# The third mixer's orders on VectorE and ScalarE are rearranged, and the compression weights are fetched at another point

### What does this kernel compute?

```python
def mlstm_mixer(h, w_in, conv_w, conv_b, w_q, w_k, w_v, w_if, b_if, ln_w, skip, w_out):
    x_in, z = jnp.split(h @ w_in, 2, axis=-1)
...
    x_conv = jax.nn.silu(conv + conv_b)
...
    hh = mlstm_chunkwise(heads(q) * ML_DH ** -0.5, heads(k), heads(v),
                         i_pre.transpose(0, 2, 1), jax.nn.log_sigmoid(f_pre).transpose(0, 2, 1))
    mu = hh.mean(-1, keepdims=True)
    var = jnp.mean(jnp.square(hh - mu), axis=-1, keepdims=True)
    hn = ((hh - mu) * lax.rsqrt(var + LN_EPS)).transpose(0, 2, 1, 3).reshape(B, S, ML_INNER)
    hn = hn.astype(h.dtype) * ln_w
    return ((hn + skip * x_conv) * jax.nn.silu(z)) @ w_out
...
    def compress(t, pe, w1, w2):
...
        return jax.nn.silu(flat @ w1) @ w2
```

### Which lines change?

In the mixer's head loop VectorE does `decays(0)` before it takes gate chunk 2; every `gate_chunks` (a low part, then a take) is parted into `gate_weights` and `take_gate`, takes come ahead of most low parts, and `add_skip` of heads 0 and 1 stands directly behind the decays of heads 2 and 3, that of head 2 ahead of chunk 12. On ScalarE four splits stand between the first and the second decay, `normalise` is parted into its squares, table load and scaling, the loads of the square-root table for heads 1 and 2 stand directly behind the decays of heads 2 and 3, and splits stand between the squares and the scaling. GpSimd issues the fetch of `w1` when the scores of all four heads are made, instead of after the last gate product. No operation is added or left out.

```diff
--- before.py
+++ after.py
@@ -1577,8 +1577,6 @@
             act.wait_ge(gcol_ready, 1)
             act.activation(emcol[:], ps[:, 6, 0:72].rearrange("p (s h) -> p s h", s=2)[:, :, 32:36], ACT.Exp,
                            scale=-1.0).then_inc(em_ready, 1)
-            ahead(PM["z", 2].u)
-            ahead(PM["z", 3].u)
 
             def decays(h):
 
@@ -1618,27 +1616,27 @@
                     e = act.activation(by_halves(h_n[:, t, :]), head_sums(t), ACT.Copy, scale=hcol[:, h, 4, t:t + 1])
                 e.then_inc(ml_scaled, 1)
 
-            def normalise(h):
-
-                squares(h)
-                root_table()
-                scale(h)
-
             decays(0)
-            gate_chunks(4, 5)
+            gate_chunks(2, 6)
             decays(1)
-            normalise(0)
-            gate_chunks(5, 6)
+            squares(0)
+            root_table()
+            scale(0)
+            gate_chunks(6, 7)
             decays(2)
-            gate_chunks(6, 8)
+            root_table()
+            gate_chunks(7, 8)
+            squares(1)
             gate_high(0)
             gate_high(1)
-            normalise(1)
             gate_chunks(8, 9)
+            scale(1)
             decays(3)
+            root_table()
             gate_chunks(9, 11)
-            normalise(2)
-            ahead(PM["z", 11].u)
+            squares(2)
+            gate_chunks(11, 12)
+            scale(2)
             gate_silu(2, 5)
             ahead(PM["z", 12].u)
             gate_silu(5, 9)
@@ -2332,23 +2330,35 @@
                     dve.scalar_tensor_tensor(out=xc, in0=turned_chunk(c), scalar=col("lnw", 4 * h + c), in1=xc,
                                              op0=ALU.mult, op1=ALU.add).then_inc(ml_done, 1)
 
-            take(PM["z", 2], z_of(2), Rm)
+            def gate_weights(c):
+
+                ahead(PM["z", c].u)
+
+            def take_gate(c):
+
+                take(PM["z", c], z_of(c), Rm)
+
             decays(0)
-            ahead(PM["z", 2].u)
-            take(PM["z", 3], z_of(3), Rm)
+            take_gate(2)
             weigh(0)
-            ahead(PM["z", 3].u)
-            gate_chunks(4, 5)
+            gate_weights(2)
+            take_gate(3)
             decays(1)
+            gate_weights(3)
+            take_gate(4)
             denominator(0)
             weigh(1)
             variance(0)
+            gate_weights(4)
             coefs(0)
-            gate_chunks(5, 6)
+            take_gate(5)
+            gate_weights(5)
             decays(2)
-            gate_chunks(6, 7)
             add_skip(0)
-            gate_chunks(7, 8)
+            gate_weights(6)
+            take_gate(6)
+            take_gate(7)
+            gate_weights(7)
             denominator(1)
             gate(0)
             gate(1)
@@ -2357,21 +2367,28 @@
             coefs(1)
             gate_low(0)
             gate_low(1)
-            gate_chunks(8, 9)
+            take_gate(8)
+            gate_weights(8)
             decays(3)
-            gate_chunks(9, 10)
             add_skip(1)
-            gate_chunks(10, 11)
+            gate_weights(9)
+            take_gate(9)
+            take_gate(10)
+            gate_weights(10)
             denominator(2)
             weigh(3)
             variance(2)
             coefs(2)
-            gate_chunks(11, 13)
+            take_gate(11)
+            gate_weights(11)
             add_skip(2)
+            take_gate(12)
+            gate_weights(12)
             gate(2)
             gate(3)
             gate_low(2)
-            gate_chunks(13, 14)
+            take_gate(13)
+            gate_weights(13)
             denominator(3)
             gate_low(3)
             gate(4)
@@ -2663,7 +2680,7 @@
                 nc.gpsimd.affine_select(out=d, in_=d, compare_op=ALU.is_ge, fill=0.0, base=0,
                                         pattern=[[0, 2], [1, P]], channel_multiplier=-1).then_inc(ml_masked, 1)
 
-            pool.wait_ge(prod_ready, M_N)
+            pool.wait_ge(ml_scored, ML_HEADS)
             pool.dma_start(w1[:], w1_d).then_inc(w1_landed, 16)
 
             pool.wait_ge(x_ready, 20)
```

### What does the profiler show before the change?

One profiled execution on the slowest core, in us unless ns is written; L12 is line 12 of the kernel. 1 busy time (PEld: TensorE's weight loads), 2 busy tenths in 40 slices (PEclk: granted clock), 3 DMA queues, 4 the chain that ended last, 5 costly groups with the idle time before them and its releaser, 6 DMA issues.

```text
span 937.4 us, 16723 instructions
## 1 busy us (share of the span) xinstructions
PE 917.8 (98%) x6111; PEld 813.3 (87%) x6111; DVE 680.7 (73%) x1252; ACT 551.2 (59%) x977; POOL 78.8 (8%) x104
## 2 busy tenths in 40 slices
PE   8999999999999999999999999999997999999997
PEld 8999888888888987888888888999897879999985
DVE  4978678767676777687766677998655767678865
ACT  5654465545455677655545546675666645377783
POOL 0000010111110000100000000000000005622200
PEclk9999999999999999999999999999999999999999
DMA  8665567665665332667555553534222475423312
GB/s 301 226 203 169 180 193 240 222 212 199 206 203 189 109 114 98 237 217 237 202 192 184 186 188 102 180 136 152 75 84 101 161 274 193 141 79 111 119 43 90
DMA packets 43757, 158.11 MB, mean 169 GB/s; under 512 B 5456, under 2 KB 6240, under 8 KB 42928
## 3 DMA queue, kind: packets, MB, share of 16 engines
q1 hardware_dynamic: 41520, 147.79, 46.3%
q0 software_dynamic: 1888, 8.77, 2.7%
q10 hardware_dynamic: 288, 0.72, 0.3%
HBM read 155.82 MB, written 1.05 MB: 167 GB/s over the span
## 4 chain that ended last, share of the span: by engine, by line
PE 80%; DVE 6%; ACT 5%; DMA 3%; POOL 3%; issue 2%; SPq 0%; ACTq 0%; DVEq 0%; POOLq 0%
PE ps L773 15%; PE ps L771 8%; PE ps L558 7%; PE ps L613 6%; PE ps L615 6%; PE ps L617 6%; PE ps L559 6%; PE ps L560 6%; DMA raw<-stream_dram 3%; POOL blocks L2680 3%; PE ps L768 2%; DVE wl L1797 2%; ACT wh L1234 2%; PE ps L1148 2%; PE ps L1097 1%
## 5 line engine op out<-in xcount | busy, mean ns | idle before, releaser
L1797 DVE TENSOR_TENSOR wl<-raw,wh 128x1024 fp32r<-128x1024 f32 x270 | 332.5, 1237 | 118.4 <-ACT wh L1234 68.4
L1234 ACT ACTIVATE wh<-raw 128x1024 fp32r<-128x1024 f32 x174 | 182.1, 1059 | 104.3 <-DMA raw<-stream_dram 96.1
L773 PE MATMUL ps<-hxa,wh 128*128 128x512 f32 x616 | 219.5, 396 | 0.0
L558 PE MATMUL ps<-hxa,wh 128*128 128x256 f32 x672 | 197.0, 293 | 3.7 <-DVE wl L1797 1.8
L559 PE MATMUL ps<-hxa,wh 128*128 128x256 f32 x672 | 190.5, 283 | 0.0
L560 PE MATMUL ps<-hxa,wl 128*128 128x256 f32 x672 | 190.4, 283 | 0.0
L771 PE MATMUL ps<-hxa,wl 128*128 128x256 f32 x616 | 171.9, 279 | 0.0
L558 PEld LDWEIGHTS ps<-hxa,wh 128*128 128x128 f32 x672 | 128.9, 192 | 11.0 <-issue 6.1
L773 PEld LDWEIGHTS ps<-hxa,wh 128*128 128x128 f32 x616 | 115.6, 188 | 23.9
L1402 ACT ACTIVATE wh<-raw 128x1024 fp32r<-128x1024 f32 x96 | 101.7, 1059 | 58.1 <-PE ps L617 20.6
L559 PEld LDWEIGHTS ps<-hxa,wh 128*128 128x128 f32 x672 | 129.1, 192 | 0.2
(11 more groups left out here) (372 smaller groups left out, 1314.2 us busy)
## 6 DMA issues: line engine op xcount, KB each, us to landing
raw<-stream_dram SPq DMA_DIRECT2D x271, 512.0 KB, 3.7
biasm<-bias_dram POOLq DMA_DIRECT2D x12, 192.0 KB, 4.2
w<-w_dram POOLq DMA_DIRECT2D x1, 2048.0 KB, 10.6
mlw<-mlw_dram POOLq DMA_DIRECT2D x1, 1056.0 KB, 6.5
x<-x_dram SPq DMA_DIRECT2D x1, 1024.0 KB, 7.8
mem<-memT_dram SPq DMA_DIRECT2D x1, 1024.0 KB, 9.7
memx<-mem_dram SPq DMA_DIRECT2D x1, 1024.0 KB, 6.0
grow<-rows_dram POOLq DMA_DIRECT2D x2, 512.0 KB, 4.0
```

The source lines that it names most:

```text
L558: pe.matmul(o, wh[:, w_s, w_cols], act[hi], start=start, stop=False, skip_group_check=True)
L773: return pe.matmul(o, wh[:, s % RING, wc], hx[:, k, :, :], start=False, stop=(k == KC - 1), skip_group_check=True)
L1234: act.activation(wh[:, v % RING, :], raw[:, v % RAW, :], ACT.Copy).then_inc(wh_ready, 1)
L1797: dve.tensor_tensor(wl[:, s % RING, :], raw[:, s % RAW, :], wh[:, s % RING, :].bitcast(F32), ALU.subtract).then_inc(wl_ready, 1)
```

### What were the times without the change?

| | |
|---|---|
| median of 3 runs | 937.94 us (937.06 to 939.06) |
| profiled execution, its own time | 939.11 us |
| span of the profile | 937.4 us |
| PE busy | 917.8 us (98%) |
| DVE busy | 680.7 us (73%) |
| ACT busy | 551.2 us (59%) |
| POOL busy | 78.8 us (8%) |
| chain that ended last | PE 80%, DVE 6%, ACT 5%, DMA 3%, POOL 3%, issue 2% |
| `w1` transfer (2048 KB), issue to landing | 10.6 us |
| `raw` stream unit (512 KB), issue to landing, median | 3.7 us |

### Did it help?

Change in run time: -1.2%.

The kernel after takes 926.71 us (median of 4 runs, 925.79 to 928.05) beside 937.68 us for the kernel before (4 runs, 937.06 to 939.06): 11.0 us less, ratio 0.9882 with a 95% interval of 0.9864 to 0.9900. The forecast was 930.4 us with 927.8 as its lower bound, so the direction was right and the gain was larger than the range allowed. The profiled execution of after took 925.97 us, with a span of 924.2 us.

The account below looks back on a forecast made before the run. TensorE was taken to set the end in the third mixer, its idle time there lost for good. Gains 5.0 + 1.1 + 0.4 + 1.2 + 0.8 = 8.5 us, about 1 us given back: 930.4 us, range 927.8 to 934.2.

Parts of the forecast that it names:

- a delay that did not come: Third mixer: ScalarE's splits, ahead of the second decay and third scaling, delay a transposition; about 1 us comes back.
- the skip additions: Value products of heads 1 to 3: additions put behind the decays run under TensorE's projection; 5.0 of 5.3 us regained.
- the clock: After the last stall, 1.82 us: granted clock 0.88 over 14 us costs 1.7 us; 1.2 us expected back.
- the bank: Ahead of a gate projection: taking gate banks before low parts removes TensorE's 1.2 us wait; counted as 1.1 us.
- the first weighed scores: TensorE's 0.6 us wait there: first decay ahead of a take and two splits removes most; counted as 0.4 us.
- The fetch of the compression weights: Out projection: the transfer moves into the mixer, ending a split's 6.93 us wait and 0.9 us of TensorE; counted 0.8 us.
- The forecast of the opposite outcome: Mixer: 2 MB transfer stretches stream transfers by 6.93 us, a transposition stalls, clock falls longer; about 939 us, slower 0.02.

### Why the direction was right and the gain larger than the range

The prediction had the mechanism of the gain and failed in its sum: it took 1 us off for a delay that did not come, and it sized the skip additions, the clock, the bank and the first weighed scores too small. It expected 930.4 us, 7.5 us less than before, and not below 927.8 us; the kernel went from 937.7 to 926.7 us.

**The main cause, and it was the one named.** In the head loop TensorE's value products must wait for a skip addition of VectorE. The prediction said that these additions stand behind a low part (VectorE's work on a weight unit) that waits for the split (ScalarE's work on the same unit), and that moved ahead of it they run under TensorE's next projection. With the three additions moved alone, the stretch from the mixer's first scores to the transposition of its result took 108.7 us instead of 115.7 (the whole change: 105.2), TensorE's waits for the skip addition went from 5.3 us to none, and the kernel took 932.1 us beside 937.5. The rest of VectorE's new order without them left the kernel at 938.4 us. Part of this gain can be had from ScalarE's side too: with only the three additions put back in the kernel after, the stretch became 2.5 us longer, not 7, and the kernel took 929.1 us. The Trainium skill, page "PSUM — Partial Sum Buffer", section "Engine vs sequencer instructions", calls the queues of ScalarE, VectorE and GpSimd strict FIFO. The trace agrees: the addition of head 0 began at 687.39 us, behind a low part that had waited 1.54 us for its split, although the transposition that it reads was over at about 685 us.

**The skip and bank terms were too small.** The skip additions were put at 5.0 us, a little below the 5.3 us of idle time that the profile shows. With the additions moved alone, the stages from one head's value products to the next became shorter by 1.38, 2.48 and 2.06 us, 5.9 us together. TensorE's wait for a PSUM bank that VectorE had not emptied was put at 1.1 us; with the additions already moved, the rest of VectorE's order took 1.46 us off its stage (13.55 to 12.09). At all three heads the idle time printed before the instruction was less than what was regained from start to start: 1.23, 2.23 and 1.82 us printed. In the kernel's stretch the additions alone give 7.0 us: these 5.9, 1.8 of the clock, and 0.7 lost again in the out projection (34.99 to 35.72 us).

**The clock was discounted without a reason.** Behind the last of these stalls a stretch of 14 us had a granted clock of 0.88; the prediction read 1.7 us lost and counted 1.2 us of it. The stage from the last value products to the last transposition went from 15.37 to 13.60 us, so 1.77 us came back, all of it; the granted clock there is 1.00 after. Of the two levels, 2.4 and 1.2 GHz, a mean of 0.88 over 14 us is 3.4 us at the lower one, and half of that is 1.7 us. The Trainium skill, page "TensorE: Matmul & The Clock Gate", section "Terms", has the same rule: the penalty is about the throttled time times the share of pulses withheld; the 1.77 us of the stage agree. This is one execution of each kernel. Over whole executions the granted clock averaged 0.9967 in 40 runs of the kernel before and 0.9985 in 4 of the kernel after; by my estimate from these, 0.0018 of 937 us, that is again 1.7 us.

**The 1 us given back did not come.** The prediction took off about 1 us because splits of ScalarE, placed ahead of the second decay and of the third scaling, would delay a transposition. The split ahead of the second decay did wait 3.09 us for its transfer, but TensorE began the value products that rest on that decay only about 9 us later; in the whole of the mixer's stretch no wait of TensorE is listed after the change. That step named a mechanism that exists on ScalarE and not on TensorE's path.

**The fetch of the compression weights.** It was put at 0.8 us. Moved alone, it shortened the out projection's stage from 34.99 to 33.85 us and changed no other; in the kernel's time (938.9 beside 937.5 us, ratio interval 0.9982 to 1.0033) this can't be seen. In the whole change the stage is 34.44 us, a gain of 0.55. With VectorE's order alone, ScalarE's and the fetch as before, it grew to 36.82 us, with a new wait of 1.0 us at its start. The forecast of the opposite outcome, that the 2 MB transfer would stretch stream transfers in the mixer and stall a transposition, did not come true: the fetch landed in 8.9 us, and no transposition waited.

**ScalarE's order was underrated.** The prediction gave it no more than a share in the 0.4 us of the first weighed scores, and the 1 us of loss. Alone it took the stretch from 115.7 to 111.6 us and the kernel to 934.1 us, at head 1 because the low part ahead of the skip addition waited 0.16 us for its split instead of 1.54. Of the 4.1 us, 1.7 are the clock, which did not fall behind the last stall there, although 1.76 us of that stall were left. Beside VectorE's order about half of the 4.1 us is the same gain won twice: apart they give 7.3 and 4.1 us, and together with the fetch's 1.2 the whole is 10.5, not 12.6. What ScalarE's order adds is the first weighed scores: from the first scores to the first value products it took 16.1 us before and with VectorE's order alone, 17.17 with ScalarE's alone, and 15.38 with both. The rest of it lies in the out projection.

**The sum.** Of the 10.5 us of the stretch, 5.9 were the skip additions, 1.5 the bank, 1.8 the clock, 0.7 the first weighed scores and 0.55 the out projection. The prediction had 5.0, 1.1, 1.2, 0.4 and 0.8, and took 1 off. So 1.0 us of the miss is the delay that did not come, 0.9 the skip additions, 0.6 the clock, 0.4 the bank and 0.3 the weighed scores, against 0.25 too much for the fetch; the last 0.5 us of the 11.0 lies outside the stretch, and no run assigns it. Nearly every term was rounded down, and the range was closed at 927.8 us, although the terms that the trace before gives without a discount add up to 5.3 + 1.2 + 1.7 + 0.6 + 0.9 = 9.7 us, or 928.2 us. Even that is 1.5 us above the measured time.

**What stays open.** TensorE waited 0.8 us before for GpSimd's block additions behind the stretch, and not at all after. The same wait measured between 0 and 1.9 us over the kernels, 1.9 us in one with the early fetch and 0 in another, together with how long the second half of those additions took (11.0 to 13.3 us). It was not settled whether it hangs on the change. Nor do the runs settle what besides the stalls decides whether the clock falls.

### What carries over to other kernels?

When a short operation that another engine waits for stands in an in-order queue behind one that itself waits for a third engine, move the short one ahead: here that was worth 7 us alone, of 10.5 for the whole change, while freeing an earlier bank alone only made the next stall longer. Add up such stalls without a discount, and count in full what a row at the lower clock cost, before taking anything off for what may go wrong; take off only what a row shows to lie on the bounding engine's path. Two rearrangements that cure the same stall from both ends do not add up.

### What did the runs show of the hardware that had not been expected?

The granted clock did not follow from the length of a stall. Behind a single wait of 1.76 us (with one of 0.85 us about 14 us ahead of it) it stayed at 1.00, and so it did behind a single wait of 1.2 us. It was 0.88 to 0.89 in the window behind waits of 1.2 and 1.8 us about 5 us apart (in two kernels), and behind one of 3.26 us.

Outside the mixer the same stall came out both ways. Here are 10 us around TensorE's wait for GpSimd's block additions (line 1016), first in the kernel with only ScalarE's order changed, then in the one with only VectorE's takes and low parts, then in the kernel after with the skip additions put back (stretch, us, busy of PE, its weight loads, DVE, ACT and POOL, granted clock, DMA share, GB/s):

```profile
805.00:815.00 10.00, 8.16 (x88) 7.76 (x87) 6.27 (x10) 1.87 (x3) 3.78 (x5) 0.83 0.37 132
...
807.00:817.00 10.00, 8.15 (x102) 7.75 (x101) 6.25 (x11) 1.83 (x4) 3.54 (x5) 1.00 0.33 116
...
800.00:810.00 10.00, 8.07 (x101) 7.67 (x100) 6.24 (x11) 1.75 (x4) 3.49 (x4) 1.00 0.34 115
```

The waits were 1.84, 1.85 and 1.93 us. TensorE was busy for about as long in each, with the same lines of the program around the wait; the clock fell only in the first. So a stall of this size may or may not cost clock, and one profiled execution does not tell which is usual.
